# A conformer block on eight cores: eight buffers in both weight rings, weight splits placed earlier in the attention stage, halo transposes in pairs

## Chip, cores and metric

The kernel runs on the 8 cores of one Trainium2 chip, one launch, all cores running the same program on their own rows of the input. The metric is the device time in microseconds of the slowest core, as the median of several runs.

## What is computed

One layer (DEPTH = 1) of a streaming encoder over 1024 tokens of width 1024, everything float32: half a SwiGLU feed-forward (2816 wide), sliding-window attention with 16 query heads and 4 key/value heads of 64, learned sinks, half a second SwiGLU feed-forward, and a final norm. The attention of a chunk of 64 tokens sees its own chunk and the one before.

```python
x = x + 0.5 * swiglu(rmsnorm(x, ffn1_norm), ffn1_w_gate, ffn1_w_up, ffn1_w_down)
hm = rmsnorm(x, mix_norm)
x = x + sink_window_attention(hm, attn_w_qkv, attn_b_qkv, attn_sinks, attn_w_o, attn_b_o)
x = x + 0.5 * swiglu(rmsnorm(x, ffn2_norm), ffn2_w_gate, ffn2_w_up, ffn2_w_down)
return rmsnorm(x, final_norm)

def swiglu(h, w_gate, w_up, w_down):
    return (jax.nn.silu(h @ w_gate) * (h @ w_up)) @ w_down
```

## The kernel before

**Tiling.** Each core owns 128 tokens and needs the 64 tokens before them (the halo) through the first FFN and for K and V, so it computes these 64 as well. All weights are read by every core as 76 pieces of 1 MB, each [128, 4, 512], in the order of their use: pieces 0 to 21 gate and up of the first FFN (11 hidden units of 256 columns, two pieces each), 22 to 32 its down projection, 33 the first half of Q's first bank, 34 K (K_PIECE), 35 the other half, 36 and 37 Q's second bank (Q[1]), 38 V (V_PIECE), 39 to 42 the output projection (O to O + 3), 43 to 64 gate and up of the second FFN, 65 to 75 its down projection.

**Precision.** A matmul takes its operands in float32r, so every weight piece is split in two: ScalarE copies it to the rounded high part hi_w (hi, L669), VectorE subtracts that from the piece and leaves the low part in the piece's own buffer (lo, L888). Activations are split in the same way (xT, hT, oT with index 0 and 1). A product is activation high times weight high, activation low times weight high (main_hi, L338) and activation high times weight low. For the halo the two parts of 64 tokens stand side by side as 128 columns of one operand.

**Rings.** Raw pieces (and their low parts) go through a ring of RAW_RING = 9 buffers, high parts through HI_RING = 6. SyncE issues piece n once piece n - 9 has been used (L286), ScalarE splits piece n once n - 6 has been used (L667). TensorE counts piece_used up at the last matmul on a piece.

**Order.** Each engine works in its own written order, with semaphores between them. In the FFNs the order is made by loops: ahead of the split of piece n, ScalarE and VectorE run after(m) for the pieces m that lie lead(m) = 3 to 5 back, which takes the results of a hidden unit (silu, product, then the high and low part of the transposed hidden unit). Between the FFNs the order is written out by hand: L801 to L849 for ScalarE, L1098 to L1161 for VectorE, L605 to L639 for TensorE. There the splits of pieces stand among the steps of the attention.

**The first FFN's halo.** TensorE leaves the halo's two products of a unit in rows 0 to 63 and rows 64 to 127 of a bank. ScalarE copies the upper rows to the lower ones (unit_halo_shift, L715, 64 x 512), VectorE adds (L957), ScalarE takes silu (L719), VectorE the product (L962), TensorE transposes the result [64, 256] in two transposes of 64 x 64 input rows and columns per 128 columns (L429), next to the two of the core's own tokens (L425).

**Last pieces of the first down projection.** HALO_LAST = 3: pieces 30 to 32 are first used for the core's own tokens alone. Then TensorE does the halo's part of 30, transposes the first half of x (turn_x, L469), the halo's part of 31, the second half of x, and the halo's part of 32. Piece 30 is counted as used at the end of its halo part. K's high matmuls (kv_hi, L515) then take x by halves: columns k = 0 to 3 wait for the low part of the first half, k = 4 to 7 for that of the second:

```python
pe.wait_ge(x_split, X_MIX + k // SLABS + 1)
```

x_scale (L930), x_hi (L703) and x_lo (L942) carry a half (or, ahead of the second FFN, a quarter) of x from the transpose to its parts. add_to_x_halo (L1070) adds the down projection to the halo. shift (L792) and take_kv_halo (L1084, L1086) add K's and V's halo products. take_q (L1093) takes a bank of Q, maxima (L984 to L999), exps (L736) and normalise (L1005 to L1007) are the softmax, o_hi (L751) and o_lo (L1016) split the attention output. The output bias is added to x at L1140.

Of the kernel before, what the change touches and what calls it, by code (L numbers as in the profile page):

```python
# [18 lines left out]
P = 128  # L19
# [5 lines left out]
HALF = 512  # L25
# [21 lines left out]
RAW_RING, HI_RING = 9, 6  # L47
# [62 lines left out]
def trunk(nc, weights, x_own, x_before, x_turned_in, cols_in, rows_in, out):  # L110
    ctx = ExitStack()
    place = [-(-nc.sbuf_base // 64) * 64]
# [20 lines left out]
    scaled = at("scaled", [P, D])  # L133
    rows = at("rows", [P, ROWS])
    cols = at("cols", [P, COLS])
    ident = at("ident", [P, P])
    fold = at("fold", [P, HALO])
    stat = at("stat", [P, 6, 6])
    eps = at("eps", [P, 1])
    ones = at("ones", [P, 1])  # L140
    last_ss = at("last_ss", [P, len(LAST_PARTS)])
    last_var = at("last_var", [P, 2])
    preload = at("preload", [P, 3])

    soft = at("soft", [P, 6, 4, 4])
    silu = [at(f"silu{b}", [P, UNIT]) for b in range(2)]
    hidden = [at(f"hidden{b}", [P, UNIT]) for b in range(2)]

    shifted = at("shifted", [P, D])
    halo_sum = at("halo_sum", [P, D])  # L150
    silu_halo = at("silu_halo", [P, UNIT])
    hidden_halo = at("hidden_halo", [P, UNIT])
# [21 lines left out]
    place[0] = end  # L174

    with ctx:
# [55 lines left out]
        own_rows, halo_rows = slice(0, P), slice(HALO, P)  # L232
# [8 lines left out]
        def unit_halo_bank(u):  # L241
            return banks[2 + u % 2]

# [90 lines left out]
        def _(pe):  # L334
# [82 lines left out]
            def turn_hidden(f, u):  # L417
# [244 lines left out]
        def _(act):  # L662
# [50 lines left out]
            def unit_halo_shift(u):  # L713
                act.wait_ge(piece_used, used(GATE_UP[0] + 2 * u + 1))
                act.activation(shifted[halo_rows, 0:HALF], unit_halo_bank(u)[0:HALO, :], ACT.Copy).then_inc(shift_done, 1)  # L715

            def unit_halo_silu(u):
                act.wait_ge(halo_summed, u + 1)
                act.activation(silu_halo[halo_rows, :], halo_sum[halo_rows, 0:UNIT], ACT.Silu,  # L719
                               scale=stat[halo_rows, RSTD, N_FFN1_HALO:N_FFN1_HALO + 1]).then_inc(silu_halo_done, 1)  # L720
# [61 lines left out]
            root(N_FFN1_HALO, halo_rows, None, SS_HALO_BANK[halo_rows, 0:1])  # L782
# [7 lines left out]
            def shift(bank, done, count):  # L790
                act.wait_ge(done, count)
                act.activation(shifted[halo_rows, 0:KV_DIM], bank[0:HALO, 0:KV_DIM], ACT.Copy).then_inc(shift_done, 1)  # L792
# [7 lines left out]

            x_hi(X_MIX)  # L801
            x_hi(X_MIX + 1)
            hi(Q[1][0])
# [5 lines left out]
            hi(Q[1][1])  # L809
            act.wait_ge(halo_summed, UNITS + 1)  # L810
            square(N_MIX_HALO, halo_rows, halo_sum[halo_rows, :])
            root(N_MIX_HALO, halo_rows, 2)

            shift(K_HALO_BANK, piece_used, used(K_PIECE))
            hi(V_PIECE)
            hi(O)
# [17 lines left out]
            hi(O + 4)  # L834
# [15 lines left out]
            for n in range(O + 8, PIECES):  # L850
# [21 lines left out]
        def _(dve):  # L872
# [79 lines left out]
            def unit_halo_sum(u):  # L952
# [4 lines left out]
                dve.tensor_tensor(halo_sum[halo_rows, 0:HALF], unit_halo_bank(u)[halo_rows, :], shifted[halo_rows, 0:HALF],  # L957
# [311 lines left out]
```

## Time and profile before

| | |
|---|---|
| median of 3 runs | 335.51 us (335.05 to 336.0) |
| the profiled execution's own time | 335.51 us |
| its span on the slowest core | 333.8 us (core 6; the others 331.7 to 332.9) |
| TensorE busy | 307.5 us, 92% of the span |
| VectorE, ScalarE, GpSimd busy | 250.0, 209.0, 12.2 us |
| moved by DMA | 83.94 MB, mean 251 GB/s |

The span runs from the first to the last instruction of one core; the execution's own time has some more around it. Stages on core 6: the start to about 22 us, the first FFN to 178.9, projections and attention to about 229, the second FFN to 327.5, the final norm to the end. A line of a timeline or a group names the engine (PE TensorE, PEld its weight loads, DVE VectorE, ACT ScalarE, SP SyncE), the line of the kernel, the operation with output and inputs, and in square brackets how long the engine had been idle and what ended that.

### The profile page before, as it was taken

The page shows a single profiled execution, that of the slowest core. Times are in us where ns is not written, and L with a number is a line of the kernel's source. Part 1 is how long each engine was busy: PE and PEld are TensorE (multiplying, and loading weights), DVE is VectorE, ACT ScalarE, POOL GpSimd, SP SyncE. Part 2 cuts the span into 40 slices and gives each one's busy share as a digit, 9 for nine tenths or more (in the row PEclk, how much of TensorE's full clock was granted, in tenths as well). Part 3 has the DMA queues.
Part 4 walks back from the last instruction along what each step waited for, and adds up shares of the span by engine and source line. Part 5 has one row for each costly group of instructions (what it writes and reads, how often), then busy time and mean ns, then how long its engine had stood idle before and what let it go on. Part 6 is the DMA issues. An engine that isn't in the chain of part 4 may idle for free.

```text
span 333.8 us, 4687 instructions; the slowest of 8 cores (331.7 to 333.8 us)
## 1 busy us (share of the span) xinstructions
PE 307.5 (92%) x1446; PEld 248.3 (74%) x1446; DVE 250.0 (75%) x273; ACT 209.0 (63%) x257; POOL 12.2 (4%) x18
## 2 busy tenths in 40 slices
PE   5759999999999999999999998689889999999992
PEld 4548788888888887788889877458668778888882
DVE  1796897886667778564447577995989999999724
ACT  2546975767755556634407987775499878687602
POOL 2470000000000000000000000000000000000000
PEclk9789999999999999999999999999999999999997
DMA  5999999976699765566619796256999999999301
GB/s 73 307 327 336 335 327 353 352 246 197 224 257 345 264 249 184 197 250 227 212 66 271 271 306 200 88 200 203 303 331 333 332 330 346 357 335 338 121 2 63
DMA packets 13782, 83.94 MB, mean 251 GB/s; under 512 B 1664, under 2 KB 2560, under 8 KB 4288
## 3 DMA queue, kind: packets, MB, share of 16 engines
q1 hardware_dynamic: 13472, 83.43, 75.8%
q8 instruction: 13, 0.21, 0.3%
q10 hardware_dynamic: 288, 0.22, 0.2%
q14 instruction: 9, 0.07, 0.1%
HBM read 83.12 MB, written 0.52 MB: 251 GB/s over the span
## 4 chain that ended last, share of the span: by engine, by line
PE 75%; DVE 9%; issue 6%; ACT 4%; DMA 3%; SPq 2%; DVEq 0%; ACTq 0%
PE bank L336 69%; DVE lo_w L888 5%; DMA raw<-weights 3%; ACT hi_w L669 2%; PE bank L425 1%; SPq L275 1%; PE bank L522 1%; PE bank L429 1%; DVE soft L988 1%; SPq L272 1%; PE bank L515 1%; PE bank L477 1%; PE bank L469 0%; ACT probs L736 0%; PE bank L510 0%
## 5 line engine op out<-in xcount | busy, mean ns | idle before, releaser
L888 DVE TENSOR_TENSOR lo_w<-raw,hi_w 128x2048 fp32r<-128x2048 f32 x73 | 165.6, 2289 | 27.4 <-ACT hi_w L669 26.8
L669 ACT ACTIVATE hi_w<-raw 128x2048 fp32r<-128x2048 f32 x73 | 137.8, 1916 | 18.5 <-PE bank L336 14.5
L336 PE MATMUL bank<-hi_w,xT 128*128 128x512 f32 x384 | 109.5, 399 | 7.9 <-DVE xT_halo L901 4.1
L336 PEld LDWEIGHTS bank<-hi_w,xT 128*128 128x128 f32 x384 | 70.5, 189 | 23.9 <-issue 9.4
L336 PE MATMUL bank<-lo_w,xT 128*128 128x512 f32 x192 | 52.8, 397 | 1.5 <-DVE lo_w L888 1.3
L336 PE MATMUL bank<-hi_w,hT 128*128 128x512 f32 (+1 forms) x188 | 49.0, 382 | 0.0
L336 PEld LDWEIGHTS bank<-lo_w,xT 128*128 128x128 f32 x192 | 36.4, 191 | 9.9 <-issue 2.1
L336 PEld LDWEIGHTS bank<-hi_w,hT 128*128 128x128 f32 x188 | 33.7, 188 | 7.4
L336 PE MATMUL bank<-hi_w,xT_halo 128*128 128x512 f32 x88 | 35.1, 399 | 0.0
L710 ACT ACTIVATE silu<-bank,stat 128x256 f32<-128x256 f32 x22 | 10.4, 473 | 36.6 <-PE bank L336 36.6
L336 PE MATMUL bank<-lo_w,hT 128*128 128x512 f32 (+1 forms) x94 | 28.1, 380 | 0.0
L336 PE MATMUL bank<-lo_w,xT_halo 128*128 128x512 f32 x88 | 24.1, 397 | 0.0
L336 PEld LDWEIGHTS bank<-lo_w,hT 128*128 128x128 f32 x94 | 17.2, 188 | 3.7
L336 PEld LDWEIGHTS bank<-lo_w,xT_halo 128*128 128x128 f32 x88 | 17.1, 194 | 3.6
L336 PEld LDWEIGHTS bank<-hi_w,xT_halo 128*128 128x128 f32 x88 | 16.8, 191 | 3.7
L336 PE MATMUL bank<-hi_w,hT_halo 128*128 128x512 f32 x44 | 17.5, 398 | 0.0
L336 PE MATMUL bank<-lo_w,hT_halo 128*128 128x512 f32 x44 | 17.4, 396 | 0.0
L948 DVE SCALAR_TENSOR_TENSOR hidden<-bank,stat,silu 128x256 f32<-128x256 f32 x22 | 10.6, 481 | 8.6 <-ACT silu L710 8.6
L336 PE MATMUL bank<-hi_w,oT 128*128 128x512 f32 x32 | 9.2, 408 | 3.6 <-DVE oT L1016 3.6
L918 DVE SCALAR_TENSOR_TENSOR x_main<-bank,x_main 128x256 f32<-128x256 f32 (+1 forms) x9 | 4.7, 541 | 10.3 <-PE bank L336 10.3
L703 ACT ACTIVATE xT<-scaled 128x256 fp32r<-128x256 f32 (+1 forms) x6 | 2.8, 489 | 14.8 <-DVE scaled L930 14.8
L725 ACT ACTIVATE hT<-bank 128x256 fp32r<-128x256 f32 x22 | 8.4, 383 | 5.8 <-PE bank L429 5.0
(128 smaller groups left out, 258.0 us busy)
## 6 DMA issues: line engine op xcount, KB each, us to landing
raw<-weights SPq DMA_DIRECT2D x73, 1024.0 KB, 8.3
raw<-weights SPq DMA_DIRECT2D x12, 256.0 KB, 8.3
rows<-rows_in SPq DMA_DIRECT2D x1, 1792.0 KB, 13.7
x_in<-x_turned_in SPq DMA_DIRECT2D x4, 192.0 KB, 7.3
x_main<-x_own SPq DMA_DIRECT2D x1, 512.0 KB, 20.3
out_dram<-scaled SPq DMA_DIRECT2D x2, 160.0 KB, 2.2
x_halo<-x_before SPq DMA_DIRECT2D x1, 256.0 KB, 20.5
out_dram<-shifted ACTq DMA_DIRECT2D x1, 192.0 KB, 2.3
```

The source lines that it names most:

```text
L272: sp.dma_start(x_in[:, k, :], x_turned_in[:, k, :]).then_inc(x_in_loaded[c], 16)
L275: sp.dma_start(raw[n][:, k, :], weights[n, :, k, :]).then_inc(first_loaded[n][k], 16)
L336: return pe.matmul(bank[:, part], lhs, rhs, start=first, stop=last, skip_group_check=True)
L425: turned = pe.transpose(bank[:, j * P:(j + 1) * P], hidden[u % 2][:, j * P:(j + 1) * P], ident[:, :])
L429: turned = pe.transpose(bank[:, 2 * P + j * HALO:2 * P + (j + 1) * HALO], hidden_halo[halo_rows, j * P:(j + 1) * P], ident[halo_rows, halo ...
L477: turned = pe.matmul(X_BANKS[X_MIX_HALO][:, k * HALO:(k + 1) * HALO], x_halo[:, k * P:(k + 1) * P], fold[:, :], start=True, stop=True)
L669: act.activation(hi_w[n % HI_RING][:, :, :], raw[n % RAW_RING][:, :, :], ACT.Copy).then_inc(hi_done, 1)
L710: act.activation(silu[u % 2][:, :], unit_bank(f, u)[:, 0:UNIT], ACT.Silu, scale=stat[:, RSTD, norm:norm + 1]).then_inc(silu_done, 1)
L725: done = act.activation(hT[:, 2 * u:2 * u + 2, 0, :], bank[:, 0:2 * P].rearrange("p (j t) -> p j t", j=2), ACT.Copy)
L888: dve.tensor_tensor(lo_w[n % RAW_RING][:, :, :], raw[n % RAW_RING][:, :, :], hi_w[n % HI_RING][:, :, :].bitcast(F32), ALU.subtract).then_i ...
L918: dve.scalar_tensor_tensor(out=x_main[:, columns], in0=bank[:, part], scalar=weight, in1=x_main[:, columns], op0=ALU.mult, op1=ALU.add).th ...
L948: dve.scalar_tensor_tensor(out=hidden[u % 2][:, :], in0=unit_bank(f, u)[:, UNIT:], scalar=stat[:, RSTD, norm:norm + 1], in1=silu[u % 2][:, :],
```

## The change

Both rings hold eight buffers. ScalarE and VectorE split pieces 36 and 37 in the loop of the first FFN already, and in the middle each split stands somewhat earlier than before; V's stands between the two halves of x on ScalarE. The output bias is added to x right after the halo's reciprocal root instead of ahead of the last splits. Loads of ScalarE's tables (for Sqrt, Exp and Silu) are provoked by one-element activations ahead of the places that need them. The halo of a hidden unit is laid out with its first 128 columns in rows 0 to 63 and its other 128 in rows 64 to 127, so that silu, product and transpose work on [128, 128]; its sum of squares and root are therefore computed for all 128 rows. The separate tile halo_sum goes; its users work in shifted. The small tiles stand elsewhere in SBUF, and scaled shares the place of silu and hidden.

```diff
-RAW_RING, HI_RING = 9, 6
+RAW_RING, HI_RING = 8, 8
@@ tiles
-    place = [-(-nc.sbuf_base // 64) * 64]
+    place = [-(-nc.sbuf_base // 1024) * 1024]
...
+    unit_tiles = place[0]
     silu = [at(f"silu{b}", [P, UNIT]) for b in range(2)]
     hidden = [at(f"hidden{b}", [P, UNIT]) for b in range(2)]
+    scaled = at("scaled", [P, D], where=unit_tiles)
...
-    halo_sum = at("halo_sum", [P, D])
-    silu_halo = at("silu_halo", [P, UNIT])
-    hidden_halo = at("hidden_halo", [P, UNIT])
+    silu_halo = at("silu_halo", [P, P])
+    hidden_halo = at("hidden_halo", [P, P])
@@ the halo of a unit
+        def halo_tile(u, part, j):
+            return unit_halo_bank(u)[part, :].rearrange("p (g j c) -> p g j c", g=2, j=2)[:, :, j, :]
+
+        def gate_and_up(u, part):
+            return shifted[part, u % 2 * UNIT:(u % 2 + 1) * UNIT].rearrange("p (g c) -> p g c", g=2)
+
+        def halo_gate(u):
+            return shifted[:, u % 2 * UNIT:u % 2 * UNIT + P]
+
+        def halo_up(u):
+            return shifted[:, u % 2 * UNIT + P:u % 2 * UNIT + 2 * P]
@@ TensorE
+                pe.matmul(SS_HALO_BANK[0:HALO, 0:1], x_squares[:, 0, OWN:], ones[:, :], start=True, stop=True)
...
-                    for j in range(2):
-                        turned = pe.transpose(bank[:, 2 * P + j * HALO:2 * P + (j + 1) * HALO],
-                                              hidden_halo[halo_rows, j * P:(j + 1) * P], ident[halo_rows, halo_rows])
+                    turned = pe.transpose(bank[:, 2 * P:3 * P], hidden_halo[:, :], ident[:, :])
@@ ScalarE
-                act.activation(shifted[halo_rows, 0:HALF], unit_halo_bank(u)[0:HALO, :], ACT.Copy).then_inc(shift_done, 1)
+                act.activation(gate_and_up(u, top_rows), halo_tile(u, halo_rows, 0), ACT.Copy)
+                act.activation(gate_and_up(u, halo_rows), halo_tile(u, top_rows, 1), ACT.Copy).then_inc(shift_done, 1)
...
-            for n in range(RESULTS_FROM, K_PIECE + 2):
+            for n in range(RESULTS_FROM, V_PIECE):
...
+            act.activation(preload[:, 3:4], eps[:, :], ACT.Sqrt)
             x_hi(X_MIX)
+            hi(V_PIECE)
             x_hi(X_MIX + 1)
-            hi(Q[1][0])
...
             x_hi(X_MIX_HALO)
-            hi(Q[1][1])
+            hi(O)
...
-            hi(V_PIECE)
-            hi(O)
+            hi(O + 1)
+            hi(O + 2)
...
             take_q(0)
-            hi(O + 1)
-            hi(O + 2)
+            act.activation(preload[:, 4:5], eps[:, :], ACT.Exp)
+            hi(O + 3)
             exps(0, 0)
-            shift(V_HALO_BANK, v_halo_done, 1)
+            exps(0, 1)
+            shift(V_HALO_BANK, ROW_V, v_halo_done, 1)
             take_q(1)
-            exps(0, 1)
-            hi(O + 3)
+            hi(O + 4)
...
-            hi(O + 4)
+            hi(O + 5)
             take_probs(1, 0)
             take_probs(1, 1)
             o_hi(1)
             act.activation(preload[:, 1:2], eps[:, :], ACT.Sqrt)
-            hi(O + 5)
             hi(O + 6)
+            hi(O + 7)
...
-            hi(O + 7)
+            hi(O + 8)
             x_hi(X_FFN2 + 2)
...
             root(N_FFN2, own_rows, 3)
-            for n in range(O + 8, PIECES):
+            act.activation(preload[:, 5:6], eps[:, :], ACT.Silu)
+            for n in range(O + 9, PIECES):
@@ VectorE
-                dve.tensor_tensor(halo_sum[halo_rows, 0:HALF], unit_halo_bank(u)[halo_rows, :], shifted[halo_rows, 0:HALF],
-                                  ALU.add).then_inc(halo_summed, 1)
+                dve.tensor_tensor(gate_and_up(u, top_rows), halo_tile(u, top_rows, 0),
+                                  gate_and_up(u, top_rows), ALU.add)
+                dve.tensor_tensor(gate_and_up(u, halo_rows), halo_tile(u, halo_rows, 1),
+                                  gate_and_up(u, halo_rows), ALU.add).then_inc(halo_summed, 1)
...
             add_to_x_halo(1, piece_used, used(Q_FIRST - 1))
-            lo(Q[1][0])
+            lo(V_PIECE)
             x_scale(X_MIX_HALO, 1)
...
             rstd(N_MIX_HALO, halo_rows, 4)
+            dve.wait_ge(square_done, 1)
+            dve.wait_ge(x_turned, 2)
+            dve.tensor_tensor(x_main[:, :], x_main[:, :], rows[:, ROW_O:ROW_O + D], ALU.add).then_inc(b_o_added, 1)
             take_kv_halo(k_first, K_HALO_BANK, ROW_K, UNITS + 2, k_first_ready)
+            lo(O)
             take_q(0)
-            lo(Q[1][1])
+            lo(O + 1)
             maxima(0)
-            lo(V_PIECE)
             take_q(1)
+            lo(O + 2)
             normalise(0, 0)
...
-            lo(O)
             maxima(1, lambda: o_lo(0))
-            lo(O + 1)
+            lo(O + 3)
             normalise(1, 0)
             normalise(1, 1)
-            lo(O + 2)
-            dve.wait_ge(square_done, 1)
-            dve.wait_ge(x_turned, 2)
-            dve.tensor_tensor(x_main[:, :], x_main[:, :], rows[:, ROW_O:ROW_O + D], ALU.add).then_inc(b_o_added, 1)
-            lo(O + 3)
+            lo(O + 4)
             o_lo(1)
-            lo(O + 4)
+            lo(O + 5)
...
                 add_to_x(O_BANKS[1], 1, 1.0, piece_used, used(O + 3), part)
+            lo(O + 6)
...
-            for n in range(O + 5, O + 8):
-                lo(n)
+            lo(O + 7)
             rstd(N_FFN2, own_rows, 5)
-            for n in range(O + 8, PIECES):
+            lo(O + 8)
+            for n in range(O + 9, PIECES):
```

## Rows read from the trace of the kernel before

**Rows 1.** The page, busy time of each engine.

```profile
PE 307.5 (92%) x1446; PEld 248.3 (74%) x1446; DVE 250.0 (75%) x273; ACT 209.0 (63%) x257; POOL 12.2 (4%) x18
```

**Rows 2.** Windows by stage: busy us of each engine (instructions), PEclk, DMA share, GB/s.

```profile
37.75:135.85 98.10, 98.10 (x441) 79.08 (x441) 74.60 (x73) 61.11 (x71) 0.00 (x0) 1.00 0.82 275
...
199.30:212.00 12.70, 9.18 (x76) 7.63 (x74) 10.82 (x19) 9.29 (x32) 0.00 (x0) 1.00 0.64 215
...
261.20:299.50 38.30, 37.69 (x173) 30.61 (x172) 37.63 (x30) 29.79 (x29) 0.00 (x0) 1.00 1.00 342
```

**Rows 3.** TensorE's waits after the start: total us, times, longest.

```profile
PE bank L336 <- DVE oT L1016: 3.6, 2, 2.1
...
PE bank L522 <- DVE lo_w L888: 1.6, 1, 1.6
```

**Rows 4.** The page, the two costliest groups.

```profile
L888 DVE TENSOR_TENSOR lo_w<-raw,hi_w 128x2048 fp32r<-128x2048 f32 x73 | 165.6, 2289 | 27.4 <-ACT hi_w L669 26.8
L669 ACT ACTIVATE hi_w<-raw 128x2048 fp32r<-128x2048 f32 x73 | 137.8, 1916 | 18.5 <-PE bank L336 14.5
```

**Rows 5.** The chain that ended last, one hidden unit's transposes: start, us.

```profile
47.10 0.22 PE bank L425 x2
47.32 0.26 PE bank L429 x2
```

**Rows 6.** Issues of weight pieces (L287): the one at 174.4, then five to 188.8.

```profile
L287 SPq DMA_DIRECT2D raw<-weights x1: 328/328/328, 174.4 to 174.4; - x1
...
DMA to landing us min/median/max: 5.6/5.6/5.6
...
DMA to landing us min/median/max: 5.2/6.8/9.3
```

**Rows 7.** Timeline, entry into the middle: start, us, instruction [idle before].

```profile
177.95 0.63 ACT L703 ACTIVATE xT<-scaled 128x512 fp32r<-128x512 f32 x1 [1.67 <-DVE scaled L930]
...
178.76 2.07 PE L515 MATMUL bank<-hi_w,xT 128*128 128x256 f32 x16
178.77 0.68 DVE L942 TENSOR_TENSOR xT<-scaled,xT 128x512 fp32r<-128x512 f32 x1
```

**Rows 8.** Windows in the start, around TensorE's longest stop.

```profile
18.40:22.00 3.60, 0.06 (x1) 0.00 (x0) 3.60 (x4) 1.08 (x2) 3.31 (x4) 1.00 1.01 349
...
23.20:26.60 3.40, 3.40 (x10) 2.65 (x9) 2.44 (x5) 0.25 (x1) 0.00 (x0) 0.50 1.01 330
```

**Rows 9.** Timeline, attention.

```profile
195.09 1.16 PE L558 MATMUL bank<-kT,qT 64*128 64x128 f32 x16
...
198.46 1.28 ACT L736 ACT_TABLE_LOAD   x1
...
199.75 0.37 ACT L736 ACTIVATE probs<-bank,soft 128x128 f32<-128x128 f32 x1
...
202.73 0.60 PE L537 MATMUL bank<-ident,q_rows 128*128 128x128 f32 x4
...
212.17 1.17 PE L336 MATMUL bank<-hi_w,oT 128*128 128x512 f32 x4 [2.14 <-DVE oT L1016]
```

**Rows 10.** Timeline, second output projection and first hidden transposes of the second FFN.

```profile
223.25 1.17 PE L336 MATMUL bank<-hi_w,oT 128*128 128x512 f32 x4 [1.44 <-DVE oT L1016]
...
243.74 0.41 PE L425 MATMUL bank<-ident,hidden 128*128 128x128 f32 x2 [1.18 <-DVE hidden L948]
```

**Rows 11.** Issues of weight pieces (L287) from 228.0 on.

```profile
L287 SPq DMA_DIRECT2D raw<-weights x26: 327/328/328, 228.0 to 302.4; - x26
...
DMA to landing us min/median/max: 5.9/8.9/11.8
```

**Rows 12.** Timeline, the last piece.

```profile
313.68 1.92 ACT L669 ACTIVATE hi_w<-raw 128x2048 fp32r<-128x2048 f32 x1 [0.54 <-DMA raw<-weights]
...
321.72 1.09 PE L336 MATMUL bank<-hi_w,hT 128*128 128x512 f32 x4
...
322.66 0.63 PE L336 MATMUL bank<-lo_w,hT 128*128 128x512 f32 x2
```

More of the change, by code:

```diff
@@ L132, in trunk @@
     xT_halo = at("xT_halo", [P, KD, 2, HALO], F32R)
-    scaled = at("scaled", [P, D])
     rows = at("rows", [P, ROWS])
[L135 to L145, printed above, removed]
+    unit_tiles = place[0]
     silu = [at(f"silu{b}", [P, UNIT]) for b in range(2)]
     hidden = [at(f"hidden{b}", [P, UNIT]) for b in range(2)]
+    scaled = at("scaled", [P, D], where=unit_tiles)
+    assert place[0] == unit_tiles + 4 * D
     shifted = at("shifted", [P, D])
-    halo_sum = at("halo_sum", [P, D])
-    silu_halo = at("silu_halo", [P, UNIT])
-    hidden_halo = at("hidden_halo", [P, UNIT])
+    silu_halo = at("silu_halo", [P, P])
+    hidden_halo = at("hidden_halo", [P, P])
     shared = place[0]
@@ L174, in trunk @@
     place[0] = end
+    cols = at("cols", [P, COLS])
+    ident = at("ident", [P, P])
+    fold = at("fold", [P, HALO])
+    stat = at("stat", [P, 6, 6])
+    eps = at("eps", [P, 1])
+    ones = at("ones", [P, 1])
+    last_ss = at("last_ss", [P, len(LAST_PARTS)])
+    last_var = at("last_var", [P, 2])
+    preload = at("preload", [P, 8])
+    soft = at("soft", [P, 6, 4, 4])
     with ctx:
@@ L781, in _ @@
             root(N_FFN1, own_rows, None, SS_BANK[own_rows, 0:1])
-            root(N_FFN1_HALO, halo_rows, None, SS_HALO_BANK[halo_rows, 0:1])
+            root(N_FFN1_HALO, own_rows, None, SS_HALO_BANK[own_rows, 0:1])
             for n in range(SLAB_WISE, RESULTS_FROM):
                 hi(n)
-            for n in range(RESULTS_FROM, K_PIECE + 2):
+            for n in range(RESULTS_FROM, V_PIECE):
                 for m in results_before(n):
@@ L788, in _, with shift @@
                 hi(n)
-            def shift(bank, done, count):
+            def shift(bank, row, done, count):
                 act.wait_ge(done, count)
-                act.activation(shifted[halo_rows, 0:KV_DIM], bank[0:HALO, 0:KV_DIM], ACT.Copy).then_inc(shift_done, 1)
+                act.activation(shifted[halo_rows, row:row + KV_DIM], bank[0:HALO, 0:KV_DIM], ACT.Copy).then_inc(shift_done, 1)
             def take_q(i):
@@ L808, in _ @@
             x_hi(X_MIX_HALO)
-            hi(Q[1][1])
+            hi(O)
             act.wait_ge(halo_summed, UNITS + 1)
-            square(N_MIX_HALO, halo_rows, halo_sum[halo_rows, :])
+            square(N_MIX_HALO, halo_rows, shifted[halo_rows, :])
             root(N_MIX_HALO, halo_rows, 2)
-            shift(K_HALO_BANK, piece_used, used(K_PIECE))
-            hi(V_PIECE)
-            hi(O)
+            shift(K_HALO_BANK, ROW_K, piece_used, used(K_PIECE))
+            hi(O + 1)
+            hi(O + 2)
             act.wait_ge(k_turned, 1)
@@ L1057, in _ @@
             rstd(N_FFN1, own_rows, 1, SS_BANK[own_rows, 0:1])
-            rstd(N_FFN1_HALO, halo_rows, 2, SS_HALO_BANK[halo_rows, 0:1])
+            rstd(N_FFN1_HALO, own_rows, 2, SS_HALO_BANK[own_rows, 0:1])
             for n in range(SLAB_WISE, RESULTS_FROM):
                 lo(n)
-            for n in range(RESULTS_FROM, K_PIECE + 2):
+            for n in range(RESULTS_FROM, V_PIECE):
                 for m in results_before(n):
@@ L1083, in take_kv_halo @@
                 dve.wait_ge(rstd_done, 4)
-                step(dve.tensor_tensor(halo_sum[halo_rows, 0:KV_DIM], halo_bank[halo_rows, 0:KV_DIM],
-                                       shifted[halo_rows, 0:KV_DIM], ALU.add))
-                dve.scalar_tensor_tensor(out=first[halo_rows, :], in0=halo_sum[halo_rows, 0:KV_DIM],
+                step(dve.tensor_tensor(shifted[halo_rows, row:row + KV_DIM], halo_bank[halo_rows, 0:KV_DIM],
+                                       shifted[halo_rows, row:row + KV_DIM], ALU.add))
+                dve.scalar_tensor_tensor(out=first[halo_rows, :], in0=shifted[halo_rows, row:row + KV_DIM],
                                          scalar=stat[halo_rows, RSTD, N_MIX_HALO:N_MIX_HALO + 1],
@@ L1114, in _ @@
             dve.wait_ge(hidden_halo_done, UNITS)
-            dve.tensor_tensor(halo_sum[halo_rows, :], x_halo[halo_rows, :], shifted[halo_rows, :], ALU.add
+            dve.tensor_tensor(shifted[halo_rows, :], x_halo[halo_rows, :], shifted[halo_rows, :], ALU.add
                               ).then_inc(halo_summed, 1)
```

12 lines of the change are left out of this document (6 added, 6 removed).

## The prediction

> **What bounds it now.** I read the page first: TensorE is busy 307.5 of 333.8 us [rows 1], so it is the bound, and only its idle time, its own instructions and whatever feeds it at the end can be had. The windows by stage then show where it idles: nowhere in the first FFN, 3.5 us in 199.3 to 212.0, next to nothing late in the second FFN; there the DMA share is 1.00 at 342 GB/s [rows 2]. TensorE's waits name the rest: 3.6 us for the low part of the attention output, 1.6 us for the low part of the V piece [rows 3]. Both stand behind VectorE, which pays 2.29 us a piece for the low split, ScalarE 1.92 us for the high one [rows 4]. The middle (178.9 to 243.7) is a queueing problem of these two; the end is a question of the weight stream.
>
> The profiled execution took 335.51 us against its span of 333.8, so 1.7 us lie around the span; the median of the three runs is 335.51 too, so the sum carries over unchanged. What a measurement of this kernel can tell from no change is about 0.3%, 1.0 us.
>
> **Halo transposes.** Per hidden unit two transposes of 64x64 (0.26 us the pair) become one of 128x128, half of the 0.22 that two take [rows 5]. That saves 0.15 us eleven times, 1.65, on the bounding engine. One more column sum is at most another small matmul pair, 0.15. Gain: 1.5. The unit's halo work gains an operation each on ScalarE and VectorE, but then works on all 128 partitions and half the columns; it hides in 23.5 and 37.0 us of idle time over 98.1 us [rows 2]. Without that cover an operation would show whole, eleven times. SBUF placement and reused tiles: nothing, bounded only by the range.
>
> **Two splits moved forward.** Pieces 36 and 37 (the second half of Q) are split during the first FFN's down projection, possible with eight high buffers, in time idle on both engines. VectorE does the last about when it should add the down result to x; that can hold the x transpose by up to a microsecond, but the next step waits for something later anyway. This takes 4.6 us of VectorE time out of the middle, and is what the change earns with.
>
> **The V split ahead of x.** ScalarE now has the V split (piece 38) between the two halves of x. Piece 38 goes into the buffer of piece 30, so it is issued when piece 30 has been used: now 174.4, then 172.9. Alone in the queue such a transfer took 5.6 us; the five of the stretch took 5.2 to 9.3 [rows 6]. I take 5.6, the same place: landed 178.5, split at 180.4. Only then comes the high part of x's second half (0.63) and on VectorE its low part (0.69) [rows 7], ready at 181.8 with 0.1 between engines. TensorE starts K at 177.3 and needs it one microsecond later. Now it waits for nothing there; then it stops 3.5 us. Queued behind on ScalarE are the square, the root and the halo shift of x; on VectorE the second halo add and the V low split.
>
> A stop like this exists in the start: PE is busy 0.06 of 3.60 us, and soon after runs 3.40 us at clock 0.50, the 1.2 GHz level [rows 8]. The price is 1.7 us if the fallen stretch lies wholly on work, 0 if it falls inside the stop or not at all; nearest to the row is most of it, 1.4, of which the next waits swallow half: 0.7.
>
> **The rest of the middle**, as a walk with these durations, each start with the present one in brackets. K's halo is finished at 190.4, 1.7 us later than now. VectorE now has the output bias (1024 columns, some 1.2 us) ahead of K's halo, and a 2.29 us low split ahead of Q's first half, which it takes at 195.6, four microseconds later than now; TensorE gets there at 195.65 and waits 0.7. Scores: 197.9 (195.1). The 1.6 us for V's low part vanish, it is long done: Q's second transpose 203.8 (202.7) [rows 9]. The split of O's third piece ahead of the first normalisation pushes the second by 1.3 us, and the first output projection starts at 213.2 (212.2). Then the removed bias and the earlier splits pay: the second half of the output projection starts at 222.8 (223.25), with next to nothing instead of 1.44 us of idle time [rows 10]. ScalarE's exponential table load costs 1.29 us on the path now (198.46 to 199.75) [rows 9], and is hidden behind VectorE afterwards, as is the Silu load.
>
> The Trainium skill ("ScalarE: Activation LUTs", section "What ACT_TABLE_LOAD costs") adds a drain of about 1.38 us to each load of 1.28; the trace shows 1.29 for both together, and decides. By the page the load would push the exponentials and the V halo behind it, and the sum would be some 0.4 us worse.
>
> From 223.25 to the end of the hidden transposes at 243.97 [rows 10] 20.7 us pass. TensorE's work in them: four output groups of 4 high matmuls at 0.93 and 2 low at 0.46 [rows 12], 5.5; four pieces of 12 such matmuls, 11.0; ten transposes at 0.11, 1.1; in all 17.6. The other 3.1 are two waits, for piece 44's low part and for the hidden units (1.18 in the idle column [rows 10]). By the walk both are ready then, 8.7 and 0.2 us early, and 3.0 go: fifth piece and on start at 240.5 (243.97), 3.45 us ahead.
>
> **The stream.** From 228.0 to 302.4 there are 26 issues; the first lands after 5.9 us at 233.9 [rows 11], the last just before its split at 313.68 [rows 12]: 79.7 us over 25, 3.19 each, and TensorE takes 2.75 and a transpose in gate and up. With eight buffers instead of nine each piece is issued one use later, so each lands when its successor does now, less the 0.45 by which the output stage is early: the last 2.7 us later. Its low part ends at 318.0 now (1.92, 2.29 and 0.1 on) and is wanted at 322.66 [rows 12], 4.7 spare; 3.45 + 2.7 is 6.15, so TensorE waits 1.5 us at the end.
>
> **Sum:** -3.45 + 1.5 + 0.7 = -1.25 us: 334.3.
>
> **Rivals.**
> A, the stream keeps up: at 342 GB/s [rows 2] a piece takes 3.07 us, and over 26 pieces that wins back 3 us, all of the wait. For it: the queue is deeper by then; against: the share was 1.00 already. -3.45 + 0.7: 332.8. Chance 0.21.
> B, the clock stays up, or V lands at the least, 5.2, and the stop is short: -1.95, 333.5. For it: a stretch can fall within the stop. Chance 0.15.
> C, the middle gives nothing: waits move along ScalarE and VectorE (b_o, O splits) so that TensorE's 3 us of waits before 243.97 come back elsewhere, with the 1.5 us of transposes paid for the stop: 335.6. The busy shares (VectorE 10.8 of 12.7 us [rows 2]) speak for it. Chance 0.17.
> D, slower: piece V takes 9.3 us as the last of the five did, in ScalarE's queue ahead of x. The stop grows by 3.7, less 0.6 swallowed: -1.25 + 3.1 = +1.9, 337.4. It decides from a landing of about 8.4 us. Against it: that transfer had two others ahead, this one has none; but all cores issue together. Chance 0.12.
> That the change doesn't do what it says is in C: the larger high ring alone moves nothing unless splits come earlier.
>
> **How the numbers follow.** The forecast has 0.35, its own range 333.4 to 335.2. Over 0.3% faster is below 334.5: nearly all of A and B and two thirds of the forecast, 0.58. Within: a quarter of the forecast and most of C, 0.25. Slower, above 336.5: D and a tail of C, 0.17. The range, 332.2 to 336.6, goes from A with a slightly shorter stop to C with the full clock price, and leaves out D and the fringe of A.
>
> **What would show it.** Right: transposes of 128x128 from the halo, the first FFN 1.5 us shorter; an idle gap of some 3.5 us inside K's high matmuls, ended by the low part of x, that ended by ScalarE's x after the V split; granted clock 0.50 shortly after on most cores; no wait for V's low part, none for the first hidden units; late in the second FFN ScalarE's splits starting at landing for many pieces, and TensorE idle before the low matmuls of the last piece. Wrong: no gap in K (then the gain is near 4 us), piece intervals off 3.19 us, or waits for normalised probabilities over 2 us.

## The result: slower by 0.8%, and the profile after

The changed kernel takes 338.16 us as the median of 10 runs (336.21 to 340.05), the kernel before 335.5 beside it (334.57 to 336.31). The ratio is 1.0078, with a 95% interval of [1.0045, 1.011]. Forecast were 334.3 us and a range from 332.2 to 336.6: the time lies outside it, and on the other side of no change. Executions in which two or more cores together ran at a clearly lower clock, which happens with any of these kernels, are left out of the ratios and kept in the medians. The profiled execution took 336.21 us, its slowest core (5) a span of 334.7.

The page's busy line of the kernel after answers to [rows 1]: the work is the same, and so is TensorE's share.

```profile
PE 308.2 (92%) x1437; PEld 251.3 (75%) x1437; DVE 249.1 (74%) x284; ACT 209.0 (62%) x271; POOL 13.6 (4%) x18
```

Eleven transposes fewer and two small matmuls for a sum more, yet 0.7 us more of busy time: the first sign that some of this work ran slower. The cores after (span, granted clock) show where to look.

```profile
core 0: 334.0 us, clock 0.960
...
core 5: 334.7 us, clock 0.963
...
core 7: 326.4 us, clock 0.997
```

Core 7, whose clock fell nowhere between the start and the final norm, is 5.3 us faster than the same core before (331.7); core 5 is slower than any core was before. The metric goes by the slowest of eight. So there is a gain in the change, and something that lowers the clock on some cores.

**The first FFN gained more than forecast.** The chain in the kernel after, one hidden unit's transposes and what follows (start, us), answers to [rows 5]:

```profile
47.52 0.22 PE bank L440 x2
47.74 0.11 PE bank L443
47.85 9.13 PE bank L350 x40
```

The halo transpose takes 0.11 instead of 0.26, as forecast, but the 40 matmuls behind it take 9.13 us as well, and took 9.31 before, as this chain of the kernel before shows:

```profile
47.58 9.31 PE bank L336 x40
```

The whole unit is 0.33 us shorter, eleven times: 3.6 us. In the down projection the matmuls stand closer too, first before, then after, in the same stretch (us, TensorE's busy time and its instructions first):

```profile
138.00:168.00 30.00, 30.00 (x130) 24.20 (x129) 17.72 (x8) 13.62 (x8) 0.00 (x0) 1.00 0.65 230
```

```profile
138.00:168.00 30.00, 30.00 (x134) 24.82 (x134) 18.43 (x9) 14.98 (x9) 0.00 (x0) 1.00 0.60 210
```

With TensorE busy throughout at full clock in both, 130 matmuls are 231 ns each and 134 are 224. The prediction put the tiles' new places at nothing.

**The K stop.** The chain that ended last in the kernel after, at the entry into the middle, follows V's piece into K:

```profile
170.24 4.84 DMA raw<-weights
...
175.16 0.04 ACT hi_w L682
175.20 1.78 issue
176.98 0.62 ACT xT L716
...
177.69 0.70 DVE xT L958
178.40 0.14 issue
178.53 1.19 PE bank L528 x8
```

V lands after 4.84 us (forecast 5.6), its split holds ScalarE to 176.98, and only then come the high and low parts of x's second half. TensorE stopped for 1.87 us; in the timeline this is

```profile
178.53 1.19 PE L528 MATMUL bank<-hi_w,xT 128*128 128x256 f32 x8 [1.87 <-DVE xT L958]
```

The stretch after it answers to [rows 8]; TensorE is busy without a gap, and the granted clock (the first figure after POOL's) is 0.51, the 1.2 GHz level:

```profile
180.20:187.10 6.90, 6.90 (x28) 6.22 (x27) 4.65 (x9) 3.58 (x4) 0.28 (x1) 0.51 0.31 129
```

Half of 6.9 us is 3.4 us lost, where the prediction had 0.7.

**The late stop.** It was in no case of the prediction. The chain of the kernel after, late in the second FFN:

```profile
280.52 13.03 DMA raw<-weights
...
293.64 0.04 ACT hi_w L682
...
295.46 0.46 ACT silu L723
...
297.87 0.49 DVE hidden L964
...
298.60 0.41 PE bank L440 x2
```

and the same place in its timeline:

```profile
293.64 1.92 ACT L682 ACTIVATE hi_w<-raw 128x2048 fp32r<-128x2048 f32 x1 [1.12 <-DMA raw<-weights]
...
295.46 0.46 ACT L723 ACTIVATE silu<-bank,stat 128x256 f32<-128x256 f32 x1
295.66 2.29 DVE L904 TENSOR_TENSOR lo_w<-raw,hi_w 128x2048 fp32r<-128x2048 f32 x1 [0.67 <-ACT hi_w L682]
...
297.87 0.48 DVE L964 SCALAR_TENSOR_TENSOR hidden<-bank,stat,silu 128x256 f32<-128x256 f32 x1
...
298.60 0.41 PE L440 MATMUL bank<-ident,hidden 128*128 128x128 f32 x2 [2.66 <-DVE hidden L964]
```

ScalarE waits for piece 68 to land (293.6) and splits it (1.92). The silu of the last hidden unit stands behind that split in its written order, and the product of that unit stands behind a low split on VectorE (2.29). TensorE has that unit's transposes in its own order ahead of piece 66, and stops. It is the order that asks for them there, not the data: hidden unit j goes with piece 65 + j of the down projection, so the last unit, number 10, is first used by piece 75. Every core stops there, for 2.5 to 3.5 us. The trace agrees with what the Trainium skill says of these two engines ("PSUM — Partial Sum Buffer", section "Engine vs sequencer instructions"): their queues are strict FIFO. The silu's inputs were there when TensorE ended its matmuls on that unit at 292.5, 2.9 us before it ran, and it did not overtake the split.

After that stop core 0 shows a lowered clock for the rest of the FFN; its windows:

```profile
289.00:296.00 7.00, 3.78 (x18) 2.83 (x17) 5.55 (x5) 4.85 (x5) 0.00 (x0) 0.98 1.00 332
296.00:305.00 9.00, 9.00 (x34) 7.28 (x34) 6.59 (x4) 7.40 (x6) 0.00 (x0) 0.83 0.99 337
305.00:328.00 23.00, 22.46 (x105) 19.29 (x103) 12.75 (x12) 6.99 (x7) 0.00 (x0) 0.82 0.19 68
```

The middle row holds a stretch at 0.50 behind the stop. The 0.82 of the last row, 4 us over 23, was on cores 0 to 3, one die, in this profile alone, and the experiments ask whether it is the kernel's.

### The profile page after: what moved, and what is told of

Same layout as the page of the kernel before. It is cut to its first block, busy times and chain, and to the rows that moved or that the text cites. A ratio compares the mean times of both kernels' runs of the same rounds, so it can differ in the third digit from the quotient of the medians.

```text
span 334.7 us, 4693 instructions; the slowest of 8 cores (326.4 to 334.7 us)
## 1 busy us (share of the span) xinstructions
PE 308.2 (92%) x1437; PEld 251.3 (75%) x1437; DVE 249.1 (74%) x284; ACT 209.0 (62%) x271; POOL 13.6 (4%) x18
## 4 chain that ended last, share of the span: by engine, by line
PE 74%; DMA 8%; issue 6%; DVE 4%; ACT 4%; SPq 1%; POOL 1%; DVEq 0%; ACTq 0%; POOLq 0%
PE bank L350 68%; DMA raw<-weights 5%; DMA x_in<-x_turned_in 3%; ACT hi_w L682 1%; PE bank L440 1%; PE bank L596 1%; PE bank L535 1%; PE bank L490 1%; DVE lo_w L904 1%; SPq L289 1%; POOL x_scaled L327 1%; PE bank L585 1%; DVE probs L1025 0%; PE bank L443 0%; DVE xT_halo L917 0%
## 5 line engine op out<-in xcount | busy, mean ns | idle before, releaser
L350 PE MATMUL bank<-hi_w,xT 128*128 128x512 f32 x384 | 111.6, 406 | 8.0 <-ACT hi_w L686 4.1
L350 PEld LDWEIGHTS bank<-hi_w,xT 128*128 128x128 f32 x384 | 72.1, 194 | 24.4 <-issue 10.1
L350 PEld LDWEIGHTS bank<-hi_w,hT 128*128 128x128 f32 x188 | 34.5, 192 | 6.7
L686 ACT ACTIVATE hi_w<-raw 128x512 fp32r<-128x512 f32 x12 | 7.3, 624 | 7.2 <-DMA raw<-weights 7.1
L440 PE MATMUL bank<-ident,hidden 128*128 128x128 f32 x44 | 8.5, 275 | 3.2 <-DVE hidden L964 2.7
L440 PEld LDWEIGHTS bank<-ident,hidden 128*128 128x128 f32 x44 | 5.7, 140 | 7.6 <-issue 5.5
```

The costliest lines, as they stand in the source:

```text
L350: return pe.matmul(bank[:, part], lhs, rhs, start=first, stop=last, skip_group_check=True)
L440: turned = pe.transpose(bank[:, j * P:(j + 1) * P], hidden[u % 2][:, j * P:(j + 1) * P], ident[:, :])
L686: act.activation(hi_w[n][:, k, :], raw[n][:, k, :], ACT.Copy).then_inc(hi_done, 1)
```

## The experiments

The theories, as the expectations use them; the letters stand for these, and one not listed is explained in the text that has it. **S**: two stops, K's and the late one, and the half clock that follows each, take away a real gain. **Q**: the late stop comes from ScalarE's written order, a silu behind a split whose piece comes late. **R**: denser work lowers the clock by itself, stops or not. **T**: with eight raw buffers the stream sets the end, whatever the order. All ratios are to the kernel before on the same chip.

**1. V's split behind x.** The change, with only this edit on ScalarE:

```diff
             x_hi(X_MIX)
-            hi(V_PIECE)
             x_hi(X_MIX + 1)
+            hi(V_PIECE)
```

> The changed kernel with the high split of the V piece moved behind the second half of x on ScalarE. Theory S (the loss is made of two stops of TensorE, inside K and before piece 66, and of the granted clock that falls after each): the stop inside K (1.4 to 2.3 us, clock 0.50 for 6.8 us after it on two cores) goes, the stop of 2.5 to 3.5 us before piece 66 stays or grows by what is won, since the stream sets it; the clock falls late in the run as before. Time 1 to 2 us under the changed kernel, ratio to the kernel before 1.000 to 1.006. Rival R (the clock falls because TensorE works more densely, stops or not): ratio at or above the changed kernel's 1.008. Rival C (the clock plays no part and each stop costs its length): the late stop takes up all that is won, ratio 1.008.

Measured: 0.9925 [0.9899, 0.9951], better than expected. The K stop is gone on every core, and no granted clock is below 1.00 around it. A shorter wait ahead of it, 0.5 to 2.0 us at the transposes of x, is left and comes up again in run 12. The late stop is there, 2.6 to 3.3 us on all cores, and six of them run at 0.50 for 3.4 or 6.8 us behind it.

**2. A short lead.** The change, with ScalarE and VectorE taking a unit's results three pieces after its matmuls through the whole second FFN, where the lead grew from 3 to 5:

```diff
-    return min(LEAD, FIRST_LEAD + n // 4 if n < GATE_UP[1] else SECOND_LEAD + (n - GATE_UP[1]) // 4)
+    return min(LEAD, FIRST_LEAD + n // 4) if n < GATE_UP[1] else SECOND_LEAD
```

> The changed kernel with the results of a hidden unit of the second FFN taken three pieces behind the splits throughout, instead of up to five. Theory S: silu of the last unit no longer waits behind the split of piece 68, so the stop before piece 66 goes, with the clock at 0.50 and 0.81 behind it; the last low split sets the end. Per core 3 us of stop and 1.7 us or more of clock less: ratio 0.990 to 0.997. Rival T (the transfers themselves are late for TensorE, the order of results doesn't matter): TensorE stops as long, but at the low matmuls of a later piece, ratio 1.006 to 1.010. Rival R: the stop goes, stretches at 0.81 stay, ratio 1.000 to 1.005.

Measured: 0.9949 [0.9933, 0.9965]. The late stop is gone with this one line, though ring, pieces and splits are the same. Left are one or two waits of 0.5 to 1.1 us for low parts of the last pieces. The K stop stays on seven cores, 1.4 to 2.3 us, with the clock at 0.50 behind it on three. On core 5 TensorE stops for 2.1 us somewhat earlier instead, at the transposes of x, and its clock falls behind that.

**3. The pairing alone, old rings and order.** The change with rings 9 and 6, and every split and table load of the middle where it was before:

```diff
-RAW_RING, HI_RING = 8, 8
+RAW_RING, HI_RING = 9, 6
@@ ScalarE
             x_hi(X_MIX)
-            hi(V_PIECE)
             x_hi(X_MIX + 1)
+            hi(Q[1][0])
...
```

> Rings of 9 and 6 and the order of the middle as before; the paired halo transposes and the SBUF placement of the change stay. The first FFN is some 4.4 us shorter as in the changed kernel; the middle is the old one; the stream, issued 4.4 us earlier, keeps its distance, so nothing stops before piece 66. Theory S: ratio 0.985 to 0.990, all clocks as in the kernel before. Rival R (a denser TensorE pulls the clock down): the clock falls to 0.81 late on some cores here too, ratio 0.995 to 1.003.

Measured: 0.9856 [0.9815, 0.9897]. Paired transposes and the tiles' new places, costed at 1.5 us together, are worth 1.4%, 4.8 us. No late stop.

**4. One buffer fewer, alone.** The kernel before with this line:

```diff
-RAW_RING, HI_RING = 9, 6
+RAW_RING, HI_RING = 8, 6
```

> The kernel before with eight raw buffers instead of nine and nothing else. Theory S: every late landing is one piece interval (3.2 us) later, silu of the last unit ends about when TensorE wants to transpose it, a stop of 0 to 0.5 us; ratio 1.000 to 1.003. Rival T (the stream was already the limit, one buffer less costs its interval): ratio 1.008 to 1.010.

Measured: 1.0112 [1.0081, 1.0143]. One raw buffer less makes the late stop in the old kernel, 1.2 to 3.0 us on all cores. The chain of this kernel's slowest core shows the same steps:

```profile
285.69 12.35 DMA raw<-weights
...
298.12 0.04 ACT hi_w L669
...
299.94 0.45 ACT silu L710
```

The kernel before has less to spare at this place than the 4.7 us that [rows 12] showed at the last piece. The last unit's product and its transposes there, on core 6:

```profile
297.75 0.48 DVE L948 SCALAR_TENSOR_TENSOR hidden<-bank,stat,silu 128x256 f32<-128x256 f32 x1
...
299.11 0.38 PE L425 MATMUL bank<-ident,hidden 128*128 128x128 f32 x2
```

The product is ready at 298.2, 0.9 us early.

**5. The change again,** unchanged, for the clock of 0.82:

> The changed kernel as it is, beside the kernels of this call. Its first profile had a clock of 0.81 from about 305 us on in four cores. Theory S: the stops are in the kernel (1.4 to 2.3 us in K, 2.5 to 3.5 us before piece 66) and come again, the clock at 0.50 behind them on some cores; the 0.81 may or may not. Without 0.81 the ratio is 1.000 to 1.004, with it 1.006 to 1.010. Rival R: 0.81 belongs to the kernel's density and comes every time.

Measured: 1.0103 [1.0065, 1.014]; the interval meets the first one, the value is above what was expected. No core shows a clock between the levels. Both stops are there on every core, with 0.50 behind K's for 10.2 us on cores 2 and 3 and less on 5 and 7. The windows of core 3, across K's stop and after it:

```profile
176.00:180.00 4.00, 1.98 (x11) 1.81 (x10) 2.44 (x3) 3.85 (x6) 0.00 (x0) 0.79 0.99 305
180.40:190.40 10.00, 10.00 (x44) 9.12 (x43) 5.67 (x14) 3.87 (x5) 0.39 (x1) 0.59 0.14 57
```

The kernel is as slow without the 0.82, so that is not the cause.

**6. Both mends,** edits 1 and 2 together:

```diff
             x_hi(X_MIX)
-            hi(V_PIECE)
             x_hi(X_MIX + 1)
+            hi(V_PIECE)
@@ lead
-    return min(LEAD, FIRST_LEAD + n // 4 if n < GATE_UP[1] else SECOND_LEAD + (n - GATE_UP[1]) // 4)
+    return min(LEAD, FIRST_LEAD + n // 4) if n < GATE_UP[1] else SECOND_LEAD
```

> The changed kernel with both edits: the V split behind the second half of x, and results of the second FFN three pieces behind the splits. Theory S: neither stop; the PE comes to the last pieces 6 to 7 us ahead of the kernel before and waits there 2 to 3 us for the stream, in short pieces. Ratio 0.985 to 0.989. Rival T (the ring of eight raw buffers costs its piece interval at the end whatever is done about the results): what is won ends in a wait for the last low parts, ratio 0.991 to 0.994.

Measured: 0.9811 [0.9756, 0.9866]; the value is below what was expected, the interval reaches into it. Now the waits at the end are those forecast for the last pieces. TensorE's waits on the slowest core:

```profile
PE bank L350 <- DVE lo_w L904: 2.0, 2, 1.1
PE bank L350 <- DVE oT L1034: 1.5, 1, 1.5
```

| | late stop there | late stop mended |
|---|---|---|
| K stop there | 1.0103 (run 5) | 0.9949 (run 2) |
| K stop mended | 0.9925 (run 1) | 0.9811 (run 6) |

By rows and columns, the K stop costs 1.4 to 1.8% and the late stop 1.1 to 1.5% with run 5, 4 to 6 us each. The first measurement of the change, 1.0078, would take a quarter of a per cent off the upper figure of each, and the runs' intervals are up to 0.6% wide to either side.

**7. The tiles' places alone.** The kernel before, its tiles starting at a multiple of 1024 bytes and the small ones moved behind hT:

```diff
-    place = [-(-nc.sbuf_base // 64) * 64]
+    place = [-(-nc.sbuf_base // 1024) * 1024]
...
-    cols = at("cols", [P, COLS])
-    ident = at("ident", [P, P])
...
@@ behind hT
+    cols = at("cols", [P, COLS])
+    ident = at("ident", [P, P])
...
```

> The kernel before with the change's SBUF placement alone: the rings begin at a multiple of 1024 bytes and the small tiles stand behind hT, so that hT and hT_halo are aligned too. Theory P (placement sets the pace of matmuls on hT): their distance goes from 231 to 236 ns to 227, 164 matmuls in the first down projection, 1.1 us shorter, ratio 0.995 to 0.998. Rival N (the pace came with the paired transposes or by chance): distance as before, ratio 0.999 to 1.001.

Measured: 0.9952 [0.9927, 0.9977], 1.6 us. The groups of down-projection matmuls in 138 to 168 us show it, first the kernel before, then this one (busy us, mean ns):

```profile
L336 PE MATMUL bank<-hi_w,hT 128*128 128x512 f32 x54 | 14.9, 396 | 0.0
```

```profile
L336 PE MATMUL bank<-hi_w,hT 128*128 128x512 f32 x58 | 15.6, 389 | 0.0
```

**8. A tenth raw buffer** in run 3's kernel:

```diff
-RAW_RING, HI_RING = 9, 6
+RAW_RING, HI_RING = 10, 6
```

> Paired transposes and placement, the old order of the middle, rings of 10 and 6. The stream is one piece further ahead than with nine. Theory S: nothing waits for the stream late in either, so the ratio is that of nine buffers, 0.984 to 0.987. Rival T (every raw buffer is worth a piece interval of the stream): 0.975 to 0.980.

Measured: 0.9838 [0.9803, 0.9873], as with nine. T would have had a gain. With enough buffers the stream binds nothing.

**9. Work in the K stop.** Run 2's kernel (K stop there, late stop gone), with eight extra matmuls where TensorE stops. They read operands that are at hand and write an idle bank; what they write is overwritten and enters no result.

```diff
+                        if k == SLABS and n == K_PIECE:
+                            for _ in range(8):
+                                pe.matmul(banks[7][:, :], x_tile(0)[0], hi_of(n)[:, 0, :], start=True, stop=True)
```

> The kernel of results three pieces behind (V split still between the halves of x), with eight matmuls of 128x512 on K's weights into an idle bank where TensorE otherwise stops in K; their result is overwritten. They take 1.8 us, about the stop. Theory S, its second half (most of the price of the stop is the clock that falls behind it): no clock of 0.50 between 170 and 190 us on any core, the wait in K under 0.6 us, ratio 0.983 to 0.988 against 0.9949 without the filling. Rival L (the price is the stop's length and what is queued behind the V split): the clock stays up but the ratio stays at 0.993 to 0.997.

Measured: 0.9829 [0.9816, 0.9841] against 0.9949 without. The second half of x comes no earlier; only TensorE's idle time is filled. The windows behind the stop on core 0, first run 2's, then this one's:

```profile
180.40:190.40 10.00, 10.00 (x49) 9.16 (x49) 6.92 (x14) 4.19 (x6) 0.39 (x1) 0.66 0.20 85
```

```profile
180.40:190.40 10.00, 10.00 (x57) 8.47 (x56) 8.36 (x16) 7.84 (x8) 0.39 (x1) 1.00 0.59 178
```

No core's clock falls between 170 and 190. 1.2% comes back, so most of what the K stop costs (1.4 to 1.8%) is the half clock behind it, not the idle time. The two runs were on different chips, each against the kernel before there.

**10. The ring's cost without the order's.** The kernel before with eight raw buffers (run 4) and edit 2's lead:

```diff
-RAW_RING, HI_RING = 9, 6
+RAW_RING, HI_RING = 8, 6
@@ lead
-    return min(LEAD, FIRST_LEAD + n // 4 if n < GATE_UP[1] else SECOND_LEAD + (n - GATE_UP[1]) // 4)
+    return min(LEAD, FIRST_LEAD + n // 4) if n < GATE_UP[1] else SECOND_LEAD
```

> The kernel before with eight raw buffers, and results of the second FFN three pieces behind the splits. Theory Q (one buffer less costs 1.1% only because silu of the last unit stands in ScalarE's queue behind the split of a piece that lands late): the stop of 1.3 to 3.0 us before piece 66 goes, ratio 0.999 to 1.003. Rival T (the stream sets the end by itself): the stop moves to the last pieces, ratio 1.008 to 1.012.

Measured: 0.9972 [0.996, 0.9984], slightly better than expected, and no wait of TensorE after 280 us on any core. Run 4 was 1.0112. With eight buffers the stream does not set the end; the order behind the stream does. Q holds, T falls a second time. A wait of 0.6 us at about 266 us, which the kernel before has on every core, is gone too, and can be part of the 0.3% below it. Q has a second side that no run tries: the same stop could be avoided in TensorE's order, with the last unit's transposes behind piece 66 or later.

**11. Nine raw buffers, seven high ones.** The same 16 buffers, split the other way. With seven high buffers each split of the middle stands one piece later, so it is piece 37 that stands behind x, and V's split comes after the halo's x:

```diff
-RAW_RING, HI_RING = 8, 8
+RAW_RING, HI_RING = 9, 7
@@ ScalarE
             x_hi(X_MIX)
-            hi(V_PIECE)
             x_hi(X_MIX + 1)
+            hi(Q[1][1])
...
-            hi(O)
+            hi(V_PIECE)
...
```

> Rings of 9 and 7, the change's order with the V split's place taken by piece 37 behind x, so every split in the middle stands one piece later than in the change; results up to five behind. The stream is a piece ahead of the change's. Theory S: no stop in K, at most 0.5 us before piece 66, ratio 0.977 to 0.982. Rival: with the first FFN and the middle 9 us shorter even nine buffers are late before piece 66, a stop of 2 us and clock 0.50 behind it, 0.985 to 0.990.

Measured: 0.9718 [0.97, 0.9736], 325.69 us, below everything expected. No K stop; late, a wait of 0.6 or 0.7 us on two cores. This edit moves one split into the first FFN and not two.

**12. The same with the short lead** of edit 2:

> As the kernel with rings of 9 and 7, and results three pieces behind. Theory S: nothing stops before piece 66, the waits for the last pieces (2.4 us in all with 8 and 8) go too: ratio 0.973 to 0.978. Rival: VectorE and not the stream is behind those waits, ratio as with 8 and 8, 0.980 to 0.982.

Measured: 0.9711 [0.9697, 0.9726], 325.73 us: the same as run 11, and below what was expected. The page's busy line and the slowest core's windows behind x and in the second FFN:

```profile
PE 303.0 (93%) x1437; PEld 248.4 (77%) x1437; DVE 248.3 (76%) x284; ACT 207.3 (64%) x271; POOL 12.9 (4%) x18
```

```profile
180.40:190.40 10.00, 9.48 (x51) 7.61 (x49) 8.36 (x17) 8.03 (x9) 0.39 (x1) 1.00 0.81 249
261.00:299.00 38.00, 38.00 (x175) 31.24 (x174) 34.59 (x27) 31.28 (x28) 0.00 (x0) 1.00 1.00 342
```

TensorE idles nowhere in 38 us while the share of the DMA engines is 1.00, and its clock is full from 28 us on until the final norm. R falls: this is the densest version, and its clock doesn't fall. What ScalarE waited for from 240 us on shows the room that the ninth buffer gives; first the changed kernel, then this one:

```profile
ACT hi_w L682 <- DMA raw<-weights: 14.9, 17, 1.8
```

```profile
ACT hi_w L682 <- DMA raw<-weights: 1.0, 2, 0.5
```

Run 12 is 1% below run 6, which has neither stop either, and the difference lies at the end: from the last unit's transposes to the last matmul of the second FFN run 12 takes 27.7 us on every core, run 6 takes 30.1 to 32.0, with waits of 1.9 to 3.0 us in it. Ahead of that the two are level, because one wait is traded for another. In run 6, as in the changed kernel, TensorE waits at the transposes of x (0.9 to 1.8 us in run 6), since VectorE has the low split of piece 37, which lands late, ahead of adding the down projection to x. In the changed kernel on core 5:

```profile
167.41 2.29 DVE L904 TENSOR_TENSOR lo_w<-raw,hi_w 128x2048 fp32r<-128x2048 f32 x1 [2.16 <-ACT hi_w L682]
...
170.10 1.29 DVE L934 SCALAR_TENSOR_TENSOR x_main<-bank,x_main 128x512 f32<-128x512 f32 x2 [0.32 <-DVE soft L1116]
...
170.94 0.63 PE L482 MATMUL bank<-ident,x_main 128*128 128x128 f32 x4 [0.78 <-DVE x_main L934]
```

With seven high buffers that split stands behind x, and no core of runs 11 and 12 has this wait. They wait 1.3 to 1.4 us at the first hidden transposes of the second FFN instead, where the changed kernel waits for nothing.

Both kernels, 11 and 12, beat the kernel before and the changed one; 9.6 us are gained on the kernel before.

## Why the prediction was wrong, by its steps

**Halo transposes (gain 1.5): direction right, size wrong.** The step counted the transposes' own durations, 0.26 to 0.11. The matmuls behind them are 0.18 us shorter as well: 0.33 us a unit, 3.6 us in all. Run 7, with the new places and the old transposes, still has 9.30 us there, so it is the transposes and not the places. [Rows 5] end one row too early for that: the next is the 9.31 us of matmuls.

**Placement (nothing): missed.** Run 7 prices it at 0.5%, 1.6 us. The prediction put it at nothing, bounded by the range only. Which of the moved tiles matters, and by what mechanism, was not tried.

**Two splits moved forward and the rest of the middle (3.45 us, with the transposes' 1.5 and the K stop in it): mechanism right, one wait wrongly put at nothing.** V's low part is waited for nowhere, the attention output's wait is 1.5 us instead of 3.6 [rows 3], the first hidden transposes of the second FFN wait for nothing. They start at 236.1 us as the median of the cores, 242.4 before: 6.3 us ahead, since transposes and places gave more than was summed. Run 11 against run 3 (both nine raw buffers, both paired, on different chips) is 0.9718 against 0.9856, 4.6 us for the new order with one split moved forward. The wait at the transposes of x was foreseen, "by up to a microsecond", and taken as free because the next step waits anyway. It is up to 1.7 us here and 2.6 in run 5, and in runs 1 and 6 nothing behind it waits, so it is paid.

The Trainium skill ("ScalarE: Activation LUTs", section "What ACT_TABLE_LOAD costs") puts a drain of about 1.38 us beside each table load. The trace shows none, and the measurement decides: the moved load takes 1.28 us and the activation behind it starts at once, in the timeline after:

```profile
197.14 1.28 ACT L835 ACT_TABLE_LOAD   x1
198.43 0.20 ACT L835 ACTIVATE preload<-eps 128x1 f32<-128x1 f32 x1
```

**The V split ahead of x (stop 3.5 against none before, clock 0.7): mechanism right, clock mis-sized.** The stop was 1.2 to 2.4 us, shorter than forecast because V landed 0.8 us sooner on the profiled core (4.6 to 5.9 us over the eight) and part of the delay showed as a wait at the transpose of x. But the clock was priced from one stretch of 3.40 us in the start [rows 8], and half of that was given to later waits. Behind the K stop it was 0.50 for 6.8 or 10.2 us on two or three cores of a profile, 3.4 to 5.1 us lost, and most of it stayed: from the end of the stop to the first output projection the changed kernel takes 31.3 to 31.5 us on the cores whose clock stays up, 33.6 and 34.2 behind 6.8 us, and run 5 takes 35.1 and 35.5 behind 10.2. The kernel before has such stretches in the middle too, which the step did not look at: behind the 2.1 us wait for the attention output six of its cores are at 0.50 for 3.4 us. With the change that wait is 1.5 us, and no core's clock falls there. The step also reasoned about one core. With eight cores and the slowest counting, the question is what happens on the worst of them.

**The stream (1.5 us at the last piece): this is the step that failed.** It moved every landing later by one use, rightly, and then asked for the slack at one consumer only, the low split of piece 75, where 4.7 us were spare. It did not ask what stands behind each waiting split in ScalarE's order. From piece 56 on ScalarE splits nearly every piece at landing, and between two splits stand silu and high part of a unit up to five pieces back; for the last unit, TensorE's order asks for that result behind one piece only, 65. There 0.9 us were spare, and the landings moved by a piece interval, 3.19 us. The price was a stop of 2.5 to 3.5 us and, on four to six cores of a profile, 0.50 behind it. The forecast's own 1.5 us are near where the late stop is mended: run 6 shows 1.9 to 2.4 for the last low parts, with TensorE further ahead than forecast.

**Luck.** Run 2 is the change without the late stop, and stands at 0.9949, 1.7 us below the kernel before, close to the forecast's 1.25. That is in part luck: the transposes (2.1 us more than summed) and the places (1.6 us) offset a K stop that costs 1.4 to 1.8% with its clock.

**The rivals.** A (stream keeps up) fell. Of B, V landed even sooner than its 5.2 us on five cores and the stop was shorter, but the clock fell on two to four cores. C's waits did not come back in the middle, except the one at the transposes of x. D was slower for another reason, a late V; V came after 5.9 us at the latest in that profile. The slower case that occurred, a result queued behind a late split, had no rival and so no chance. With the measured sizes in percent, no stop gives -1.9 (run 6), the K stop adds 1.4 and the late stop 1.5: +1.0, run 5's value by construction of the table. The first measurement was +0.8.

**What stays open.** Why one profile of the changed kernel had 0.82 on four cores for 23 us; why behind the same stop one core's clock falls for 3.4 us, another's for 10.2 and a third's not at all; what the last unit's transposes would give if they stood later in TensorE's order.

## What to carry to other kernels

When a change makes pieces land later, look at every instruction that stands behind a waiting one in the written order of its engine, and take the slack there, not at the last piece; keep results that TensorE wants soon ahead of any split that may wait for a transfer, and ask whether TensorE's own order wants them sooner than their first use. Price a new stop of the bounding engine on eight cores by the worst core's clock behind it, several microseconds, and ask whether idle time there can be filled with work. A raw and a high buffer are equally large here and worth different amounts, so try the division of the same memory (nine and seven) before taking the equal one.

## What the hardware showed unexpectedly

Behind a stop of some 2 us in work that is otherwise dense, TensorE was at the 1.2 GHz level for 3.4 to 10.2 us on some cores. The Trainium skill ("TensorE: Matmul & The Clock Gate", section "What's actually happening") says that activity is what releases the throttle; run 9 agrees, as eight matmuls of 512 columns whose result nobody reads were worth 1.2% of the whole kernel. Granted shares in the traces are 0.50 and 1.00, but for that one profile.

Two 64-row transposes of the halo behind two 128-row ones cost TensorE 0.18 us a unit beyond their own time, against one more 128-row transpose. Whether that is the switch of rows or the one instruction more was not separated. And where tiles lie in SBUF moved a matmul's spacing by 3% (231 to 224 ns between 138 and 168 us, with 130 and 134 matmuls, and 134 in run 7 too).
